# Last norm's third tile: statistics from ScalarE's accumulated sums, and another order of the stores

## The edit

ScalarE now computes, for tile 2, minus the mean (two Identity passes over PSUM with accumulated sums, and one tiny addition) and the sums of squared deviations (two Square passes, one before and one after its work on tile 0). VectorE no longer takes statistics of tile 2; it adds the two sums of squares, forms variance + eps after it has finished tile 1, and adds the negated mean when it centres tile 2. GpSimd takes the power for tile 1 before the two halves of tile 0, and that for tile 2 behind the first half. The last store is now half 1 of tile 0. Three semaphores of earlier stages are replaced by VectorE's common one.

```diff
+        sums = sb("sums", [128, 6])
@@ sync engine
-            for t in (1, 0, 2):
-                for n in range(2):
-                    if t == 0:
-                        sp.wait_ge(y_pool, n + 1)
-                    else:
-                        sp.wait_ge(y_done, 2 * (t - 1) + n + 1)
-                    o = slice(n * 512, (n + 1) * 512)
-                    sp.dma_start(y_out[t * 128:(t + 1) * 128, o], xy[:, t, o]).then_inc(y_stored, 16)
+            for t, n in ((1, 0), (1, 1), (0, 0), (2, 0), (2, 1), (0, 1)):
+                if t == 0:
+                    sp.wait_ge(y_pool, n + 1)
+                else:
+                    sp.wait_ge(y_done, 2 * (t - 1) + n + 1)
+                o = slice(n * 512, (n + 1) * 512)
+                sp.dma_start(y_out[t * 128:(t + 1) * 128, o], xy[:, t, o]).then_inc(y_stored, 16)
@@ ScalarE
+            for n in range(2):
+                act.wait_ge(comb_mm, 6 * last_pair + NT * (n + 1))
+                act.activation((sig, gate_c)[n][:, :], bank[last_banks[2 * (NT - 1) + n]][:, :], ACT.Identity, scale=-1.0 / D,
+                               accum_out=sums[:, n:n + 1]).then_inc(row_sum, 1)
+            act.wait_ge(row_sum, 2)
+            act.activation(sums[:, 2:3], sums[:, 0:1], ACT.Identity, bias=sums[:, 1:2]).then_inc(row_sum, 1)
+            act.wait_ge(row_sum, 3)
+
+            def squares(n):
+                act.activation(act_h[:, n, :], bank[last_banks[2 * (NT - 1) + n]][:, :], ACT.Square, bias=sums[:, 2:3],
+                               accum_out=sums[:, 3 + n:4 + n]).then_inc(row_square, 1)
+
+            squares(0)
             act.wait_ge(y_shift, 1)
             for n in range(2):
                 act.activation(xy[:, 0, n * 512:(n + 1) * 512], bank[last_banks[n]][:, :], ACT.Identity,
                                scale=rstd[:, 0:1], bias=shift[:, 0:1]).then_inc(y_scaled, 1)
+            squares(1)
@@ GpSimd
             row_rstd(NT)
+            row_rstd(NT + 1)
...
                 pool.tensor_tensor(xy[:, 0, o], xy[:, 0, o], lnp[:, 0, o], ALU.mult).then_inc(y_gained, 1)
-                row_rstd(NT + 1 + n)
                 pool.wait_ge(y_gained, n + 1)
                 pool.tensor_tensor(xy[:, 0, o], xy[:, 0, o], lnp[:, 1, o], ALU.add).then_inc(y_pool, 1)
+                if n == 0:
+                    row_rstd(NT + 2)
@@ VectorE, centre(t)
-                    dve.scalar_tensor_tensor(b[:, :], b[:, :], mv[:, t, 0:1], lnp[:, 0, n * 512:(n + 1) * 512],
-                                             ALU.subtract, ALU.mult).then_inc(y_centred, 1)
+                    if t < NT - 1:
+                        mean, how = mv[:, t, 0:1], ALU.subtract
+                    else:
+                        mean, how = sums[:, 2:3], ALU.add
+                    dve.scalar_tensor_tensor(b[:, :], b[:, :], mean, lnp[:, 0, n * 512:(n + 1) * 512],
+                                             how, ALU.mult).then_inc(y_centred, 1)
+
+            def last_variance():
+
+                dve.wait_ge(row_square, 2)
+                link(dve.tensor_tensor(sums[:, 5:6], sums[:, 3:4], sums[:, 4:5], ALU.add))
+                dve.tensor_scalar(veps[:, NT - 1:NT], sums[:, 5:6], 1.0 / D, EPS, ALU.mult, ALU.add).then_inc(ln_var, 1)
@@ VectorE, the tail
-            for t in range(NT):
+            for t in range(NT - 1):
                 half_stats(t, 0)
             sums_stats(0)
             sums_stats(1, between=shift_0)
             dve.wait_ge(ln2_in, 32)
             centre(1)
-            sums_stats(2)
             finish(1)
+            last_variance()
             centre(2)
             finish(2)
```

More of the change, by code:

```diff
@@ L251, in build @@
         gate_s = sb("gate_s", [128, 1])
-        kept = (KC + 2 * H) * T + 3 * NT * DR - (4 * D + 3 * T + 2 * SLOTS + 3 * 512 - NT * 128 + 2 * NT + 1) - 2 * PW
+        sums = sb("sums", [128, 6])
+        kept = (KC + 2 * H) * T + 3 * NT * DR - (4 * D + 3 * T + 2 * SLOTS + 3 * 512 - NT * 128 + 2 * NT + 7) - 2 * PW
         with ExitStack() as gap:
@@ L283, in build @@
         chan_mm, c_out, u_out, conv_ready = map(sem, ("chan_mm", "c_out", "u_out", "conv_ready"))
-        gn_var, gn_rstd, o_free, o_ready_m = map(sem, ("gn_var", "gn_rstd", "o_free", "o_ready_m"))
+        gn_var, gn_rstd, o_ready_m = map(sem, ("gn_var", "gn_rstd", "o_ready_m"))
         kd_ready, stp_mm, stp_out = sem("kd_ready"), sem("stp_mm"), sem("stp_out")
@@ L291, in build @@
             sem, ("ln1_t_in", "wr_ready", "wr_sum_in", "wr_sum_mm", "wr_sum_out"))
-        row_shift, row_off, norm_ready, h_gain, h_ready = map(
-            sem, ("row_shift", "row_off", "norm_ready", "h_gain", "h_ready"))
+        row_shift, norm_ready, h_ready = map(sem, ("row_shift", "norm_ready", "h_ready"))
         half_gathered, first_xg, first_xg_v = map(sem, ("half_gathered", "first_xg", "first_xg_v"))
@@ L312, in build @@
         out_ready_v, y_shift, y_scaled, y_gained = map(sem, ("out_ready_v", "y_shift", "y_scaled", "y_gained"))
+        row_sum, row_square = sem("row_sum"), sem("row_square")
         y_pool, y_centred, y_done = map(sem, ("y_pool", "y_centred", "y_done"))
@@ L1489, in _ @@
                                             gmv[:, t, h, 0:1], grs[:, t, h:h + 1], ALU.subtract, ALU.mult)
-                ins.then_inc(o_free, 1)
-                dve.wait_ge(o_free, t + 1)
+                link(ins)
                 dve.tensor_tensor(qo[:, t, :], qo[:, t, :], gg[:, t, :], ALU.mult).then_inc(o_ready_m, 1)
@@ L1555, in logit_offset @@
                 dve.wait_ge(row_shift, t + 1)
-                dve.scalar_tensor_tensor(lg[:, t, :], wr_sum[:, 0, :], shift[:, t:t + 1], wr_sum[:, 1, :],
-                                         ALU.mult, ALU.add).then_inc(row_off, 1)
-                dve.wait_ge(row_off, t + 1)
+                link(dve.scalar_tensor_tensor(lg[:, t, :], wr_sum[:, 0, :], shift[:, t:t + 1], wr_sum[:, 1, :],
+                                              ALU.mult, ALU.add))
             def router_sums():
@@ L1571, in gain_and_offset @@
             def gain_and_offset():
-                for n, op in enumerate((ALU.mult, ALU.add)):
-                    for t in range(NT):
[L1575 to L1578, removed]
+                for t in range(NT):
+                    ins = dve.tensor_tensor(hid[:, t, :], hid[:, t, :], lnp[:, 0, :], ALU.mult)
+                link(ins)
+                for t in range(NT):
+                    dve.tensor_tensor(hid[:, t, :], hid[:, t, :], lnp[:, 1, :], ALU.add).then_inc(h_ready, 1)
             iota = cst[:, C_IOTA:C_IOTA + E]
```

## The computation

```
def layer_norm(x, g, b):
    mu = mean(x, axis=-1)
    var = mean(square(x - mu), axis=-1)
    return (x - mu) * rsqrt(var + LN_EPS) * g + b

h = layer_norm(alpha * x + token_mixer(x), ln1_g, ln1_b)
y = layer_norm(alpha * h + moe(h), ln2_g, ln2_b)      # moe: top 4 of 32 clamped-SwiGLU experts
```

## Baseline

| | |
|---|---|
| median of three runs | 1121.43 us |
| profiled execution, its own time | 1120.33 us |
| its span in the profile | 1118.3 us |
| TensorE matmuls busy | 1076.1 us, 96% of the span |
| VectorE / ScalarE / GpSimd busy | 332.7 / 201.0 / 91.0 us |
| DMA | 436.27 MB, mean 390 GB/s |
| last slice of 40 (28 us): PE, DVE, ACT, POOL, DMA in tenths | 4, 4, 1, 2, 3 |

### Its profile

One profiled execution on the slowest core, in us unless ns is written; L12 is line 12 of the kernel. 1 busy time (PEld: TensorE's weight loads), 2 busy tenths in 40 slices (PEclk: granted clock), 3 DMA queues, 4 the chain that ended last, 5 costly groups with the idle time before them and its releaser, 6 DMA issues.

```text
span 1118.3 us, 13609 instructions
## 1 busy us (share of the span) xinstructions
PE 1076.1 (96%) x5558; PEld 543.7 (49%) x5558; DVE 332.7 (30%) x600; ACT 201.0 (18%) x348; POOL 91.0 (8%) x50
## 2 busy tenths in 40 slices
PE   9999999999999999999999989999998989898994
PEld 6889978353434343434443434343434343433431
DVE  3487984512121212121313120212131313121114
ACT  3244313120102020202010101020111111111101
POOL 4675500000000000000000000000000000000002
PEclk9999999999999999999999999999999999999998
DMA  9970299999999999999999999999999999999993
GB/s 352 328 233 1 87 384 379 427 426 425 425 430 427 426 429 425 428 428 428 427 429 430 426 429 430 427 427 430 428 427 430 430 427 428 430 427 428 427 428 151
DMA packets 55747, 436.27 MB, mean 390 GB/s; under 512 B 8032, under 2 KB 18016, under 8 KB 28992
## 3 DMA queue, kind: packets, MB, share of 16 engines
q1 hardware_dynamic: 49184, 428.68, 92.0%
q10 hardware_dynamic: 6528, 7.09, 1.8%
HBM read 431.78 MB, written 3.97 MB: 390 GB/s over the span
## 4 chain that ended last, share of the span: by engine, by line
PE 64%; DMA 27%; DVE 0%; ACT 0%; POOL 0%; issue 0%; DVEq 0%; SPq 0%; ACTq 0%; POOLq 0%
DMA ring<-w_down 24%; PE bank L997 24%; PE bank L1023 17%; PE bank L933 8%; PE bank L623 4%; DMA old_rooms<-w_down 3%; PE bank L1046 1%; PE bank L834 1%; PE bank L1048 1%; PE bank L978 1%; PE bank L1006 1%; PE bank L759 1%; PE bank L824 1%; PE bank L752 1%; PE bank L771 1%; PE bank L774 1%
## 5 line engine op out<-in xcount | busy, mean ns | idle before, releaser
L997 PE MATMUL bank<-ring,xg 128*64 128x512 f32 x1536 | 345.6, 595 | 8.5 <-DMA ring<-w_gu 8.5
L997 PEld LDWEIGHTS bank<-ring,xg 128*64 128x64 f32 x1536 | 105.0, 136 | 211.6 <-issue 186.6
L1023 PE MATMUL bank<-ring,act_t 128*64 128x512 f32 x672 | 150.7, 594 | 7.2 <-DMA ring<-w_down 7.2
L997 PE MATMUL bank<-old_rooms,xg 128*64 128x512 f32 x496 | 112.4, 595 | 5.0 <-DMA old_rooms<-w_gu 5.0
L1735 DVE SCALAR_TENSOR_TENSOR oo_lo<-oo_raw,gate_s,oo_hi 128x512 fp32r<-128x512 f32 x32 | 24.0, 752 | 310.0 <-ACT oo_hi L1262 310.0
L1763 DVE TENSOR_SCALAR gate_c<-bank 128x512 f32<-128x512 f32 x32 | 22.1, 692 | 258.1 <-PE bank L997 258.1
L933 PEld LDWEIGHTS bank<-onehot,hid 128*128 128x128 f32 x720 | 85.9, 196 | 12.2 <-issue 12.2
L1023 PEld LDWEIGHTS bank<-ring,act_t 128*64 128x64 f32 x672 | 46.3, 137 | 90.9 <-issue 77.9
L933 PE MATMUL bank<-onehot,hid 128*128 128x128 f32 x720 | 88.8, 283 | 0.0
L1749 DVE TENSOR_TENSOR xy<-xy,bank 128x512 f32<-128x512 f32 x84 | 52.7, 683 | 107.7 <-PE bank L1048 107.7
L1339 POOL TENSOR_TENSOR rstd<-veps,minus_half 128x1 f32<-128x1 f32 x6 | 3.3, 546 | 966.6 <-DVE veps L1525 966.6
(11 more groups left out here) (238 smaller groups left out, 943.2 us busy)
## 6 DMA issues: line engine op xcount, KB each, us to landing
ring<-w_gu SPq DMA_DIRECT2D x90, 2048.0 KB, 30.6
ring<-w_down SPq DMA_DIRECT2D x41, 2048.0 KB, 33.1
old_rooms<-w_gu SPq DMA_DIRECT2D x30, 2048.0 KB, 31.4
old_rooms<-w_down SPq DMA_DIRECT2D x13, 2048.0 KB, 33.0
ring<-w_in SPq DMA_DIRECT2D x13, 1024.0 KB, 14.4
ring<-w_gu SPq DMA_DIRECT2D x12, 1024.0 KB, 10.6
old_rooms<-w_down SPq DMA_DIRECT2D x6, 1024.0 KB, 16.0
over_q<-w_down SPq DMA_DIRECT2D x3, 2048.0 KB, 18.1
```

The lines of the kernel that those rows point to most:

```text
L997: mm = pe.matmul(bank[2 * a + n][64 * hf:64 * hf + 64, :], xg[:, c, 64 * a:64 * a + 64], w[:, col:col + 512], start=False, stop=(c == KC - 1))
L1023: mm = pe.matmul(bank[b][64 * hf:64 * hf + 64, :], act_t[:, a, c % 4, 64 * (c // 4):64 * (c // 4) + 64], w[:, c % run, hf * 512:(hf + 1) * ...
```

## Timing with the edit

Change in run time: -0.14%.

| | before | changed |
|---|---|---|
| median of 22 runs each | 1121.08 us (1120.61 to 1121.66) | 1119.43 us (1118.97 to 1120.5) |
| span of the profiled execution | 1118.3 us | 1117.9 us |

The ratio is 0.9986, with a 95% interval of 0.998 to 0.9992: faster, by 1.65 us, and clear of noise. It is 0.14%, so it falls within the 0.2% to which the prediction gave a chance of 0.50.

A forecast was written before the change was run, and what follows sets the result against it. The prediction took the tail behind the last matmul as the bound: last store issued 1.6 us earlier and landing 0.3 sooner, 1.9 us off 1121.4, giving 1119.5 us. The range was 1117.8 to 1121.6.

The forecast's parts named there:

- the 0.2% to which the prediction gave a chance of 0.50: Whole kernel: time within 0.2% of the kernel before, chance 0.50; faster by over 0.2% had 0.42, slower 0.08.
- Only the tail counts; the earlier stages get nothing.: Tail behind the last matmul, from near 1105.6 us of 1118.3: all gain there; earlier stages only swap semaphores, given nothing.
- Tile 0 starts on ScalarE at about 1107.4 instead of 1107.63: ScalarE after the last matmul: Identity pass, tiny addition and Square pass, some 1.8 us, before tile 0 starts at 1107.4.
- the strongest way to a slower kernel: ScalarE: Square needs a new table or accumulating passes cost far more than 0.73 us; about 1122.5 us; slower had chance 0.08.
- GpSimd ends tile 0 0.75 us earlier: GpSimd in the tail: four 1.27 us passes with one 0.54 us power between instead of two, ending 1113.75 instead of 1114.50.
- VectorE ends tile 2 at 1113.2 instead of 1114.71: VectorE in the tail: saves a statistics pass and the wait for tile 1's power, adds one tiny operation, ending about 1113.2.
- The last store goes out 1.6 us earlier.: Store queue at the end of the tail: last store issued at about 1113.8 instead of 1115.4, 1.6 us earlier.
- It lands sooner by 0.3 us, with less of a queue.: Last store, after issue: lands in about 2.1 us instead of 2.5 with less queue ahead, counted as another 0.3 us.
- The foretold 1.9 us: Whole kernel: sum of the earlier issue and faster landing of the last store, 1.9 us off 1121.4.

## Looking back

### Why the prediction was right, and where two of its steps missed

The main cause: the changed kernel is 1.65 us faster (1119.43 against 1121.08 us) because the last store of y is issued 1.11 us earlier after the last expert's matmul, and lands with less of a queue ahead of it. That takes two things at once, tile 2 ready before tile 0's last half and an order of the stores that sends it first: with the old order put back alone the kernel took 1120.87 us, with only the statistics back on VectorE 1120.03. Nothing before the tail matters: with the replaced semaphores of the earlier stages put back the kernel took 1119.60 us and the tail was as long, 15.86 us.

The parts are not additive, and that is the lesson. Lengths of the tail, from VectorE's copy behind the last expert's matmul to the end of the span, and medians against the kernel before of the same runs:

| kernel | tail, us | against before | median against before, us |
|---|---|---|---|
| before | 17.33 | | |
| all of the change but the stores' order | 17.05 | -0.28 | -0.24 |
| the stores' order alone | 16.94 | -0.39 | -0.62 |
| all but the statistics on ScalarE | 16.45 | -0.88 | -1.08 |
| the whole change | 15.86 | -1.47 | -1.65 |

The arithmetic's change makes tile 2 ready 1.03 us earlier: 0.54 of it by the statistics' move, 0.49 by GpSimd's new order (with the statistics back on VectorE and GpSimd's order kept, tile 2 was still 0.49 us earlier than before). In the old order of the stores its two stores stand behind that of tile 0's last half, which is ready only 0.26 us earlier, so the queue gives nearly all of it back. The new order alone can't gain much either, since tile 2's last half is the last data then. The tails in this table are read from one profiled execution each, to some 0.05 us. The intervals against the kernel before, of some 0.1% or 1 us to each side, do not separate neighbours in it; for the old order and for the order alone they include a ratio of 1. Single runs on one chip say more: with the whole new tail (and the old semaphores) 11 runs took 1118.92 to 1120.02 us, with the old order of the stores 1120.64 to 1121.55, with the order alone 1120.04 to 1121.42, so the whole change is apart from both. With the statistics on VectorE they took 1119.76 to 1121.22, which overlaps; its 0.59 us rest on the trace, and on medians and tails giving the same order. GpSimd's order was not tried alone.

Point by point:

- *Only the tail counts; the earlier stages get nothing.* Right, as shown with the semaphores put back.
- *Tile 0 starts on ScalarE at about 1107.4 instead of 1107.63, since two passes and a tiny addition stand ahead of it.* Right: 0.31 us earlier where 0.23 was foretold. ScalarE, not VectorE, is what bounds it: the shift was ready at 1108.16, 0.5 us earlier than before, and the Square pass ran to 1108.40. An accumulating pass with its read took 0.72 us, from 1106.66 to 1107.38, where 0.73 was counted, and the trace has no table load in the tail. So the strongest way to a slower kernel did not come.
- *GpSimd ends tile 0 0.75 us earlier, since one power of 0.54 us goes from between its four passes.* Missed: 0.26 us. From its first pass on tile 0 to the end GpSimd took 6.01 us (1109.30 to 1115.31), against 5.95 before (1108.55 to 1114.50): taking out the power, 0.51 us, saved nothing. Two things ate it. A pass that needs the one just ahead started 1.34 us after it, where passes with a power between them went back to back at 1.22: 0.12 us at each of two places. And GpSimd waited 0.28 us for tile 2's variance. The rows of the kernel before that show the 1.22 us:

```profile
1108.55 1.27 POOL L1360 TENSOR_TENSOR xy<-xy,lnp 128x512 f32<-128x512 f32 x1 [1.15 <-ACT xy L1303]
...
1109.77 0.54 POOL L1339 TENSOR_TENSOR rstd<-veps,minus_half 128x1 f32<-128x1 f32 x1
...
1110.28 1.26 POOL L1363 TENSOR_TENSOR xy<-xy,lnp 128x512 f32<-128x512 f32 x1
...
1111.50 1.27 POOL L1360 TENSOR_TENSOR xy<-xy,lnp 128x512 f32<-128x512 f32 x1
...
1112.72 0.55 POOL L1339 TENSOR_TENSOR rstd<-veps,minus_half 128x1 f32<-128x1 f32 x1
```

- *VectorE ends tile 2 at 1113.2 instead of 1114.71, with one tiny operation added.* The mechanism was right and a term mis-sized: 1.03 us instead of 1.5. The tiny addition of two 128x1 sums took 0.91 us, where one tiny operation was counted and such ones took 0.15 to 0.2. Part of that was made up by a gain that the prediction had not named: tile 2's power came early enough by GpSimd's new order that VectorE's last two passes started 0.3 us sooner behind the ones before them. The addition ended at 1111.93, GpSimd's addition of 128x512 at 1111.90. Written with one of the sums as a per-partition scalar it took 0.20 us beside the same GpSimd operation, GpSimd's wait was gone, and the tail was 0.46 us shorter (15.40 us); tile 2 was then ready 1.75 us earlier than in the kernel before. A tensor_tensor of 96x1 took 0.16 us in the same kernel with GpSimd idle, so neither the operation nor its small size costs that by itself. The Trainium skill, in "SBUF — State Buffer", section "Who interferes with whom", says that a VectorE instruction with two SBUF inputs contends with a GpSimd instruction that reads SBUF, and that the second to issue is blocked until the first has finished. The trace agrees: VectorE came second, and was held to GpSimd's end and 0.03 us more. No run separates the second tensor from other differences between the two forms of the addition.
- *The last store goes out 1.6 us earlier.* It was 1.11, short by 0.49: just what GpSimd's tile 0 fell short of (0.26 us instead of 0.75), since in the changed kernel the last store waits for that half. VectorE's slow addition reached the store only through GpSimd's wait of 0.28 us.
- *It lands sooner by 0.3 us, with less of a queue.* Right, though the 2.5 and 2.1 us that it was taken from differ by 0.4: from the last issue to the end it was 2.9 us before and 2.6 after (2.9 again with the old order of the stores, 2.4 with the addition in its other form). No run separates the reasons. It fits the rate at which the data moves: while these stores ran, the DMA engines moved 360 to 405 GB/s in both kernels, so a store of 256 KB takes about 0.7 us (0.65 to 0.73, an estimate from that rate). Before, the last three were issued 0.37 and 0.48 us apart, faster than that; in the changed kernel they were 0.66 and 0.57 apart.

The foretold 1.9 us was thus too much by 0.4 in the tail and by 0.25 in the medians; the time came out 0.1 us from the one named, 1119.43 against 1119.5, and that is partly luck: the baseline of 22 runs was 0.35 us under that of the first three, which made up for the gain that did not come.

### What to carry to other kernels

Where the last outputs go out through one queue that waits for each in turn, sort the stores by when their data is ready after the change, not before it: here the same change of the arithmetic made the tail 0.28 us shorter in the old order and 1.08 in the new (16.94 to 15.86). Before an operation is taken out of a chain on one engine, look at what it was hiding there: a dependent neighbour's latency, or another engine's lateness. And give a small VectorE operation beside a busy GpSimd one tensor and a per-partition scalar rather than two SBUF tensors, as far as its arithmetic allows it.

### What the runs showed of the hardware

- VectorE's 128x1 tensor_tensor of two SBUF tensors took 0.91 us while GpSimd ran a 128x512 tensor_tensor on SBUF, ending 0.03 us behind it, and 0.02 in the two other profiles with this tail; as tensor_scalar with one of the two as its scalar it took 0.20 us beside the same operation. A tensor_tensor of 96x1 with GpSimd idle took 0.16 us.
- ScalarE's sum along the row comes with the pass: an Identity pass with a constant scale took 0.60 us and the read of its accumulator 0.19 us, overlapped, 0.72 us together. Two Identity passes of the same size without a sum, but with scale and bias per partition, took 1.45 us together. The Square passes were 0.69 us, with no table load between Identity and Square.
- On GpSimd an operation that waits for the result of the 128x512 pass before it started 1.34 us after that pass, one that doesn't 1.22 us.
- With the last three stores of 256 KB issued 0.37 to 0.48 us apart the slowest took 2.5 us from the end of its issue to landing, with one such gap and one of 0.66 us 2.3 to 2.4, with both gaps of 0.55 us or more at most 2.2.
